# Feed forward's up projection: the hi weights multiply hi and lo tokens in one product of 512 columns

### What is the reference?

```python
SEQ, D_MODEL, D_FF, CONV_WIDTH = 256, 1024, 2816, 3

def conv_ffn(h, w_up, conv_w, conv_b, w_down):
    u = h @ w_up                                   # 256 x 1024 times 1024 x 5632
    s = u.shape[1]
    up_pad = jnp.pad(u, ((0, 0), (CONV_WIDTH - 1, 0), (0, 0)))
    uc = conv_b + sum(conv_w[i] * up_pad[:, i:i + s] for i in range(CONV_WIDTH))
    gate, val = jnp.split(uc, 2, axis=-1)
    return (jax.nn.silu(gate) * val) @ w_down

x = x + conv_ffn(rms_norm(x, ffn_norm_g[l]), w_up[l], conv_w[l], conv_b[l], w_down[l])
```

### Which lines change?

PE: for each group of 128 outputs and each piece of depth, the hi weights now multiply hi and lo tokens side by side in one product of 512 columns (256 hi, 256 lo tokens); the lo weights still multiply the 256 hi tokens, summed onto the first 256 columns. So a half has 16 products of 512 and 16 of 256 columns. The two token tiles become slices of one tile, so that one operand reaches both; it is read as two runs of 256. Each group has a bank of its own: `UBANK` steps by 2, four halves fill the eight banks.

The two sums (columns 0 to 255 and 256 to 511) must be added. ScalarE copies the first into `U` as before; a new VectorE `tensor_tensor` of 128x512 adds the second onto it, two in a round, each behind that half's split in VectorE's order and behind ScalarE's copy. The convolution's first tap and the release of the banks now wait for that addition (`u_v`) where they waited for the copy (`u_ev`). The counts of `u_v` in a round go from 9 to 11.

```diff
-        hb = [sb(f"hb{z}", P1 + 2048 * z, 2048, R) for z in range(2)]
+        hb_pair = sb("hb", P1, 4096, R)
+        hb = [hb_pair[:, 2048 * z:2048 * z + 2048] for z in range(2)]
...
-        UBANK = [(4 + j) % 8 for j in range(22)]
+        UBANK = [(4 + 2 * j) % 8 for j in range(22)]
+        def up_sums(j):
+            return v(psum_all[:, 512 * UBANK[j]:512 * UBANK[j] + 1024], 2)
+
+        hp_pair = hb_pair.rearrange("p (z k n) -> p k z n", z=2, k=8)
...
         def up_pe(q):
             for j in range(22):
                 q.wait_ge(s["split"], 2 * j + 2)
-                b = take(q, UBANK[j])
+                hi, lo = half_w(j)
                 for h in range(2):
-                    t = proj3(q, b[:, 256 * h:256 * h + 256], half_w(j), 128 * h, hp, 8, lambda k: [(s["nlo"], FIRST_PARTS + 3 + k // 4)])
+                    b = take(q, UBANK[j] + h)
+                    c = slice(128 * h, 128 * h + 128)
+                    for k in range(8):
+                        q.wait_ge(s["nlo"], FIRST_PARTS + 3 + k // 4)
+                        mm(q, v(b, 2), hi[:, k, c], hp_pair[:, k, :, :], k == 0, False)
+                        t = mm(q, b[:, 0:256], lo[:, k, c], hp[0][:, k, :], False, k == 7)
+                    free[UBANK[j] + h] = [(s["u_v"], 11 * (j // 2) + j % 2 + 1)]
                 t.then_inc(s["half_mm"], 1)
-                free[UBANK[j]] = [(s["u_ev"], j + 1)]
...
-                    e.activation(U[:, 2 * z:2 * z + 2, 2:258], v(psum[UBANK[j]], 2), ACT.Copy).then_inc(s["u_ev"], 1)
+                    e.activation(U[:, 2 * z:2 * z + 2, 2:258], up_sums(j)[:, :, 0:256], ACT.Copy).then_inc(s["u_ev"], 1)
                 for n, g in enumerate((2 * i, 2 * i + 1, 22 + 2 * i, 23 + 2 * i)):
-                    q.wait_ge(s["u_ev"], 2 * i + n // 2 + 1)
+                    q.wait_ge(s["u_v"], 11 * i + n // 2 + 1)
...
                 for z in range(2):
                     split_ve(q, 2 * i + z + 3)
+                    q.wait_ge(s["u_ev"], 2 * i + z + 1)
+                    o = U[:, 2 * z:2 * z + 2, 2:258]
+                    e.tensor_tensor(o, up_sums(2 * i + z)[:, :, 256:512], o, ADD).then_inc(s["u_v"], 1)
```

More of the change, by code:

```diff
@@ L2014, in up_sc @@
                     q.wait_ge(s["a_lo"], i - 1)
-                    e.activation(U[:, 2 * z:2 * z + 2, 2:258], v(psum[UBANK[j]], 2), ACT.Copy).then_inc(s["u_ev"], 1)
+                    e.activation(U[:, 2 * z:2 * z + 2, 2:258], up_sums(j)[:, :, 0:256], ACT.Copy).then_inc(s["u_ev"], 1)
                 for n, g in enumerate((2 * i, 2 * i + 1, 22 + 2 * i, 23 + 2 * i)):
-                    q.wait_ge(s["u_ev"], 2 * i + n // 2 + 1)
+                    q.wait_ge(s["u_v"], 11 * i + n // 2 + 1)
                     e.activation(Uc[:, n, :], U[:, n, 2:258], ACT.Identity, scale=col("conv_w", 88 + g), bias=col("conv_b", g)).then_inc(s["u_c"], 1)
-                q.wait_ge(s["u_v"], 9 * i + 4)
+                q.wait_ge(s["u_v"], 11 * i + 6)
                 e.activation(Uc[:, 0:2, :], Uc[:, 0:2, :], ACT.Silu).then_inc(s["u_s"], 1)
-                q.wait_ge(s["u_v"], 9 * i + 9)
+                q.wait_ge(s["u_v"], 11 * i + 11)
                 e.activation(ap_[0][:, 2 * i:2 * i + 2, :], Uc[:, 0:2, :], ACT.Copy).then_inc(s["a_hi"], 1)
@@ L2032, in up_ve @@
                     e.scalar_tensor_tensor(out=Uc[:, n, :], in0=U[:, n, 1:257], scalar=col("conv_w", 44 + g), in1=Uc[:, n, :], op0=MUL, op1=ADD).then_inc(s["u_v"], 1)
-                    q.wait_ge(s["u_v"], 9 * i + 2 * n + 1)
+                    q.wait_ge(s["u_v"], 11 * i + 2 * n + 3)
                     e.scalar_tensor_tensor(out=Uc[:, n, :], in0=U[:, n, 0:256], scalar=col("conv_w", g), in1=Uc[:, n, :], op0=MUL, op1=ADD).then_inc(s["u_v"], 1)
                 q.wait_ge(s["u_s"], i + 1)
-                q.wait_ge(s["u_v"], 9 * i + 8)
+                q.wait_ge(s["u_v"], 11 * i + 10)
                 e.tensor_tensor(Uc[:, 0:2, :], Uc[:, 0:2, :], Uc[:, 2:4, :], MUL).then_inc(s["u_v"], 1)
```

### What does the profiler show before the change?

The page is one execution under the profiler, slowest core; times in us unless marked ns, Lnnn a source line. Parts: engine busy times, 40 slices in busy tenths (PEclk is TensorE's granted clock), DMA queues, the critical chain, the costliest instruction groups (busy, mean ns, idle before and its releaser), DMA issues.

```text
span 1061.4 us, 19424 instructions
## 1 busy us (share of the span) xinstructions
PE 911.6 (86%) x8462; PEld 706.2 (67%) x8462; DVE 551.6 (52%) x1020; ACT 358.2 (34%) x698; POOL 76.0 (7%) x113
## 2 busy tenths in 40 slices
PE   9999999999999999999999998667655666657784
PEld 8787777489999888988989965334333343334442
DVE  4775688858888766798867643211112121211211
ACT  5710355246776536456553341000001010000002
POOL 3022710000000000331010000000000000000000
PEclk9999999999999999999999999988888887989878
DMA  9545453695554565876549899999999999999994
GB/s 350 164 165 185 143 190 120 219 286 170 160 174 174 202 233 190 267 233 215 179 148 387 350 386 426 430 427 430 426 431 427 429 428 429 430 427 429 426 431 200
DMA packets 76715, 316.21 MB, mean 298 GB/s; under 512 B 4087, under 2 KB 28064, under 8 KB 64208
## 3 DMA queue, kind: packets, MB, share of 16 engines
q1 hardware_dynamic: 71972, 302.24, 72.5%
q0 software_dynamic: 4512, 12.62, 4.0%
q10 hardware_dynamic: 140, 0.04, 0.0%
HBM read 311.72 MB, written 1.06 MB: 295 GB/s over the span
## 4 chain that ended last, share of the span: by engine, by line
PE 61%; DMA 25%; DVE 7%; ACT 3%; issue 3%; ACTq 0%; SPq 0%; POOL 0%; DVEq 0%
PE ps L486 59%; DMA w<-in_w_up 18%; DMA w<-in_w_down 4%; DMA w<-in_w_gate 3%; DVE sp L1940 1%; DMA rot<-q 1%; PE ps L612 1%; PE ps L2803 1%; DVE acc L1003 0%; ACT hts L2937 0%; DVE wr L680 0%; DVE w L1041 0%; ACTq L3200 0%; ACT sp L1931 0%; DVE q L2314 0%
## 5 line engine op out<-in xcount | busy, mean ns | idle before, releaser
L486 PE MATMUL ps<-w,xg 128*32 128x256 f32 x2016 | 156.5, 469 | 96.7 <-DMA w<-in_w_up 75.8
L486 PE MATMUL ps<-hb,sp 128*128 128x256 f32 x1824 | 224.4, 283 | 0.0
L486 PEld LDWEIGHTS ps<-hb,sp 128*128 128x128 f32 x1824 | 218.6, 188 | 3.0 <-issue 2.5
L486 PEld LDWEIGHTS ps<-w,xg 128*32 128x32 f32 x2016 | 83.3, 130 | 167.5 <-issue 143.6
L1940 DVE TENSOR_TENSOR sp<-w,sp 128x1024 fp32r<-128x1024 f32 x122 | 144.6, 1220 | 37.5 <-ACT sp L1931 37.4
L1931 ACT ACTIVATE sp<-w 128x1024 fp32r<-128x1024 f32 x122 | 122.3, 1052 | 46.0 <-PE ps L486 42.4
L3013 DVE TENSOR_TENSOR cst<-ps,cst 64x256 f32<-64x256 f32 x31 | 13.3, 428 | 214.6 <-ACT cst L2924 214.6
L2924 ACT ACTIVATE cst<-ps 64x256 f32<-64x256 f32 x31 | 11.7, 377 | 309.8 <-PE ps L486 309.8
L3039 DVE TENSOR_TENSOR ost<-ps,cst 32x256 f32<-32x256 f32 x120 | 50.5, 420 | 103.3 <-PE ps L486 100.5
L486 PE MATMUL ps<-w,hts 128*32 128x256 f32 x1024 | 63.6, 390 | 13.1 <-ACT hts L2937 10.3
L486 PE MATMUL ps<-sp,ab 128*128 128x512 f32 x264 | 61.7, 395 | 0.0
(11 more groups left out here) (430 smaller groups left out, 1304.7 us busy)
## 6 DMA issues: line engine op xcount, KB each, us to landing
w<-in_w_down SPq DMA_DIRECT2D x36, 2048.0 KB, 35.8
w<-in_w_gate SPq DMA_DIRECT2D x32, 2048.0 KB, 28.1
w<-in_w_up SPq DMA_DIRECT2D x31, 2048.0 KB, 33.1
w<-in_w_in SPq DMA_DIRECT2D x13, 2048.0 KB, 9.5
w<-in_w_up SPq DMA_DIRECT2D x22, 1024.0 KB, 7.6
w<-in_w_ada SPq DMA_DIRECT2D x8, 2048.0 KB, 8.7
w<-in_w_out SPq DMA_DIRECT2D x4, 2048.0 KB, 8.0
w<-in_w_ada POOLq DMA_DIRECT2D x8, 768.0 KB, 5.8
```

The costliest lines, as they stand in the source:

```text
L486: return q.eng.matmul(o, l, r, start=start, stop=stop, skip_group_check=True)
```

### How long did it take before?

| | |
|---|---|
| median of the runs | 1062.64 us |
| profiled execution, its own time | 1063.16 us |
| its span, from first to last instruction | 1061.4 us |
| PE busy | 911.6 us (86%) |
| PE weight loads busy | 706.2 us (67%) |
| VectorE busy | 551.6 us (52%) |
| ScalarE busy | 358.2 us (34%) |
| up projection, on PE | 222.8 to 348.2 us |
| down projection, on PE | 348.2 to 410 us |
| DMA-bound expert stage | from about 600 us to the end |

### What happened to the run time?

Run time went up by 0.86%.

The changed kernel takes 1072.6 us (median of five runs, 1071.07 to 1074.64), the kernel before 1062.63 beside it: ratio 1.0086, interval 1.0068 to 1.0104 (an estimate of its own; the medians alone lie 10.0 us apart, 0.94%). So it is slower, by 9 to 10 us; the forecast was 1071.3. The profiled execution took 1071.07 us, 7.9 more than that of the kernel before.

The account below looks back on a forecast made before the run. PE bounds up and down projection before; after the change VectorE and its exchange with ScalarE bound the up stage. A later down projection (6.8) plus low clock (1.9) add 8.7 us to 1062.64: 1071.3 us, range 1066.5 to 1074.5.

Parts of the forecast that it names:

- The loop becomes the bound, 11.94 us a round: Up projection: with two additions VectorE and its exchange with ScalarE take 11.94 us a round, where PE needs 11.26.
- The stop before the down projection, from half 20's bank: First down product waits for half 20's addition, starting at about 355.05 instead of 348.24: +6.8 us; PE stands near 7.
- Small stops before halves 16, 18 and 20: Up projection: PE waits for late splits, about 1.5 us in pieces, of 8.4 us standing still in all.
- Products save 1.6 us: Up projection on PE: each set of three takes 0.3518 us instead of 0.3564; 352 sets save 1.6 us.
- The clock, +1.9: Down projection: after PE's stop the granted clock falls to 0.50 for some us, costing +1.9 us (none to 2.7).
- All of it reaches the end: After the down projection: later stages move with PE, nothing queued ahead absorbs the delay, so all 8.7 us reach the end.
- The rival that the additions fit by busy time: Up projection: VectorE needs 11.02 us a round, under PE's 11.26; PE stays the bound, 1061.0 or 1060.2 us; chance 5%.

Follow-up runs that it names:

- the new order: Changed kernel with ScalarE splitting half 2i + 5 ahead of its copy of `a_hi`, VectorE taking that split between the product and `a_lo`: ratio 0.9998, median 1062.84 us.
- other banks: Changed kernel with the down projection in banks 0 to 3 in place of 2 to 5: ratio 1.0006 to the kernel before.
- the products alone: Changed kernel with VectorE's additions left out, wide products kept, taps and banks waiting for ScalarE's copy: ratio 0.9985 to the kernel before.
- the filled stop: Changed kernel with 14 products that nobody reads in PE's stop before the down projection: ratio 1.006, median 1070.04 us (28 products, too long: 1.0101).
- the second profile: Changed kernel, no further edit, run again beside the one with 14 unread products: ratio 1.0092 to the kernel before, median 1072.75 us.
- the new order and banks: Changed kernel with half 2i + 5 split earlier, around `a_hi`, and the down projection in banks 0 to 3: ratio 0.9984, median 1061.37 us.

### Why the prediction came out, point by point

- *The loop becomes the bound, 11.94 us a round.* Held: 11.93 in the trace, and each piece of the sum is found in it (an addition 0.60, the 1.61 to the first split 292.08 - 290.47). The run with the additions alone gives the same delay with the old products; the new order removes it and keeps the additions.
- *The stop before the down projection, from half 20's bank.* Held: first down product at 354.84 (355.05 forecast), 6.71 us idle, released by the addition. The run with other banks shows that the bank is what turns the lag into a stop.
- *Small stops before halves 16, 18 and 20, together 1.5 us.* Right in size, but the halves were wrong: the splits that come late are those of halves 17, 19 and 21, the first of their rounds, behind the exchange around `a_lo`. From the first up product to the end of the last one PE takes 348.13 - 222.58 = 125.55 us, where the same products took 123.83 undisturbed (the products alone): 1.7 us lost, of which the gaps before halves 19 and 21 show 0.92. With the 6.71 that makes 8.4, as forecast. The sum doesn't contain these stops, since the end is set by VectorE.
- *Products save 1.6 us.* Held: where VectorE doesn't hold PE up, 352 sets of three take 123.76 us, 0.3516 each (0.3518 forecast), and save 1.65. Reading the operand in two runs cost nothing that shows here. As forecast, this term had no part in the end.
- *The clock, +1.9.* Held within its bounds: from the first down product to line 2103 it takes 55.01 us, 53.17 before, so 1.8 in the profiled execution; against the filled stop it was 2.5 in the second profile. The filled stop shows the cause. The Trainium skill, TensorE: Matmul & The Clock Gate, Why this matters for your kernels, asks to avoid idle gaps between bursts of matmuls because the clock falls back; the 0.50 behind a stop of 6.71 us and the 1.00 behind the filled one agree.
- *All of it reaches the end.* Nearly: +8.44 us at line 2103 are +7.60 at 498.76. This step missed by 0.8 us, which goes in the first part of the second block. VectorE's timelines show where, first the kernel before, then the changed one:

```profile
458.70 0.69 DVE L2311 TENSOR_TENSOR rot<-rot,cst 128x512 f32<-128x512 f32 x1 [1.06 <-DMA rot<-q]
```

```profile
466.29 0.69 DVE L2324 TENSOR_TENSOR rot<-rot,cst 128x512 f32<-128x512 f32 x1
```

The kernel before stood still 1.06 us here for a small transfer; the changed kernel comes later and finds it done, and from this operation on it is 7.59 us late. Why the transfer came earlier against VectorE's work was not tried. From there on nothing is absorbed (+7.60 at the first expert load, +7.9 at the end).

- *The rival that the additions fit by busy time.* It fell as a forecast, but it names what could be had. VectorE with its 21.17 of 23.00 us was never full, and PE, busy for all 23.00, was not the bound. With the order changed, VectorE's 21.58 us fit under PE's pace, and the time is near the rival's (1061.0 forecast for it; 1062.84, and 1061.37 with the other banks too). The Trainium skill, Perfetto Trace Analysis, Identifying the Most-Contended Engine, goes by occupancy, for TensorE by the weight loads' busy share among others. By these shares VectorE is ahead after the change (21.17 against 20.17), which agrees, but it is ahead with the new order and banks as well (21.58 against 20.15), where PE sets the pace.

The profiled execution lies 0.8 us under its forecast (1071.9), the median 1.3 above its own. That it comes so close has some luck in it: the 0.8 us absorbed were not foreseen, and how long the low clock lasts (3.36, 4.75 and 5.23 us in three profiles) moves the time by about a microsecond. Beyond that the runs differ for reasons that stay open: the filled stop, whose clock stayed at 1.00, spreads as much as the changed kernel, and 22 runs of the kernel before lie between 1060.74 and 1068.69.

### What carries over to other kernels?

Before work is added to an engine that looks 85% busy, follow one round of its exchange with its neighbours: what it has to spare is the wait for the engine that sets the pace, and that was 0.42 us a round, not 15%. If the work doesn't fit, look first at the order (what stands behind a wait that could stand before it) and at which buffer the next stage takes first: here these two edits, not less work, turned 10 us lost into 1.4 us won (by the medians). And read a long stop of PE as more than its length: behind the stops of 6.6 to 6.7 us the clock was half for 3.4 to 5.2 us, behind the one of 0.96 us it was not.

### What was not expected of the hardware?

- A plain float32 product of 256 columns in the program is two matmuls in the trace: 28 gave 56, in 12.25 us, so 0.44 for each product of the program, where a float32r product of 256 columns takes 0.119.
- The stretch at half the clock after a stop of nearly the same length (6.6 to 6.7 us) differed between three profiles: 3.36 and 5.23 us in the changed kernel, 4.75 with the additions alone.
